# Rotary embedding: the exchange of rows done by transfers within SBUF instead of by a matmul

**Profile.** The page is one execution under the profiler, slowest core; times in us unless marked ns, Lnnn a source line. Parts: engine busy times, 40 slices in busy tenths (PEclk is TensorE's granted clock), DMA queues, the critical chain, the costliest instruction groups (busy, mean ns, idle before and its releaser), DMA issues. The chain is left out here.

```text
span 1299.1 us, 27195 instructions
## 1 busy us (share of the span) xinstructions
PE 1257.0 (97%) x10208; PEld 1217.9 (94%) x10208; DVE 875.5 (67%) x1457; ACT 708.3 (55%) x1221; POOL 403.9 (31%) x376
## 2 busy tenths in 40 slices
PE   8998879799999999999999999999999999999997
PEld 7988779799999999998999999999988999999997
DVE  6656667577777765666667777855766567777755
ACT  4654558445566654555544666644455445666642
POOL 2020100722333421130135643413620237434313
PEclk9999989999999999999999999999999999999999
DMA  7633344466465666554565466666444563666662
GB/s 249 191 114 114 98 130 130 130 194 184 157 190 185 189 184 188 156 160 131 149 191 165 132 193 184 186 188 187 131 146 130 167 191 115 181 192 192 181 185 89
DMA packets 60288, 212.70 MB, mean 164 GB/s; under 512 B 6688, under 2 KB 7968, under 8 KB 60064
## 3 DMA queue, kind: packets, MB, share of 16 engines
q1 hardware_dynamic: 60192, 211.39, 53.4%
HBM read 210.31 MB, written 1.05 MB: 163 GB/s over the span
## 5 line engine op out<-in xcount | busy, mean ns | idle before, releaser
L1337 DVE TENSOR_TENSOR wlo<-raw,whi 128x1024 fp32r<-128x1024 f32 (+1 forms) x400 | 494.8, 1238 | 267.0 <-ACT whi L697 262.6
L1022 PE MATMUL bank<-xhi,whi 128*128 128x256 f32 x2240 | 642.0, 287 | 13.7 <-DVE wlo L1337 12.0
L1023 PE MATMUL bank<-xlo,whi 128*128 128x256 f32 x2240 | 628.5, 281 | 0.0
L1024 PE MATMUL bank<-xhi,wlo 128*128 128x256 f32 x2240 | 628.4, 281 | 0.0
L697 ACT ACTIVATE whi<-raw 128x1024 fp32r<-128x1024 f32 (+1 forms) x400 | 415.5, 1040 | 155.9 <-PE bank L1024 150.8
L1022 PEld LDWEIGHTS bank<-xhi,whi 128*128 128x128 f32 x2240 | 427.0, 191 | 30.6 <-DVE wlo L1337 17.0
L1024 PEld LDWEIGHTS bank<-xhi,wlo 128*128 128x128 f32 x2240 | 424.7, 190 | 0.0
L1023 PEld LDWEIGHTS bank<-xlo,whi 128*128 128x128 f32 x2240 | 423.0, 189 | 0.6
L598 POOL TENSOR_TENSOR fprod<-ugate,uval 128x256 f32<-128x256 f32 x66 | 92.0, 1394 | 213.3 <-DVE uval L1683 207.7
L1022 PE MATMUL bank<-fhi,whi 128*128 128x256 f32 x528 | 148.7, 282 | 0.0
L1024 PE MATMUL bank<-fhi,wlo 128*128 128x256 f32 x528 | 148.4, 281 | 0.0
(11 more groups left out here) (202 smaller groups left out, 1311.6 us busy)
## 6 DMA issues: line engine op xcount, KB each, us to landing
raw<-in_w_win SPq DMA_DIRECT2D x140, 512.0 KB, 3.5
raw<-in_w_up SPq DMA_DIRECT2D x132, 512.0 KB, 3.6
raw<-in_w_down SPq DMA_DIRECT2D x48, 448.0 KB, 3.5
raw<-in_w_merge SPq DMA_DIRECT2D x32, 512.0 KB, 4.0
raw<-in_w_out SPq DMA_DIRECT2D x24, 512.0 KB, 3.5
raw<-in_w_down SPq DMA_DIRECT2D x24, 512.0 KB, 3.5
x<-in_x SPq DMA_DIRECT2D x4, 256.0 KB, 4.9
rgw<-in_rg_w SPq DMA_DIRECT2D x1, 1024.0 KB, 10.6
```

The source lines that it names most:

```text
L1022: pe.matmul(ps, whi[:, slot, w], hi, start=first, stop=False)
L1023: pe.matmul(ps, whi[:, slot, w], lo, start=False, stop=False)
L1024: return pe.matmul(ps, wlo[:, slot, w], hi, start=False, stop=last)
L1337: dve.tensor_tensor(wlo[:, n % RING, w], raw[:, n % RING, w], whi[:, n % RING, w].bitcast(f32), ALU.subtract) \
```

**Starting point.**

| | before |
|---|---|
| time, median of 3 | 1296.03 us |
| the profiled execution: time, span | 1300.93 us, 1299.1 us |
| TensorE matmul busy | 1257.0 us, 97% |
| VectorE busy | 875.5 us, 67% |
| ScalarE busy | 708.3 us, 55% |
| GpSimd busy | 403.9 us, 31% |
| mean granted TensorE clock | 0.988 |
| DMA packets, data | 60288, 212.70 MB |

**Computes.**

```python
def apply_partial_rope(t, cos, sin):
    tf = t.astype(jnp.float32)
    half = ROT_DIM // 2                       # 8
    x1, x2, rest = tf[..., :half], tf[..., half:ROT_DIM], tf[..., ROT_DIM:]
    c, s = cos[:, :, None, :], sin[:, :, None, :]
    out = jnp.concatenate([x1 * c - x2 * s, x2 * c + x1 * s, rest], axis=-1)
    return out.astype(t.dtype)

def hybrid_layer(x, cos, sin, w_in, ...):     # SEQ 256, D_MODEL 1024, float32
    proj = jnp.einsum('bsd,de->bse', x, w_in)
    u_pool, q, k, v, xc, gate_b, gate_c, gate_logits = jnp.split(proj, ...)
    o_a = multiscale_pool_mixer(u_pool, w_pool, pool_scale)
    q = apply_partial_rope(q.reshape(B, S, N_Q_HEADS, HEAD_DIM), cos, sin)   # 8 heads
    k = apply_partial_rope(k.reshape(B, S, N_KV_HEADS, HEAD_DIM), cos, sin)  # 2 heads
    o_b = sliding_window_gqa_sinks(q, k, v, sinks)
    o_c = short_gated_conv(xc, gate_b, gate_c, conv_w)
    ...
```

**Modification.** The exchange matrix and its ten matmuls go. SyncE instead issues four transfers for each of two groups of tiles in each layer, which copy 8 rows of each half of each head from the tile to the place of the other half in tiles that the gates use later (`GATE2` to `GATE2 + 4`). GpSimd clears these five tiles at the start of a layer, the sign moves into the frequencies, VectorE multiplies the copy by the sines in place, and ScalarE writes the first gate only when all five rotations are done. The rotations stood at units 2, 4, 5, 6 and 7 and now stand at units 5, 6, 8, 9 and 10.

```diff
     for l in range(LAYERS2):
         b = START[f"win2{l}"]
-        at(b + 2, "rope", l, 0)
         at(b + 3, "turn_v2", l)
-        for i in range(4):
-            at(b + 4 + i, "rope", l, 1 + i)
+        for i, n in enumerate((5, 6, 8, 9, 10)):
+            at(b + n, "rope", l, i)
@@ constants
-            c[head + half + i, CONST["swap"] + head + i] = -1.0
-            c[head + i, CONST["swap"] + head + half + i] = 1.0
             f = np.float32(500000.0) ** (-np.float32(2 * i) / np.float32(16))
-            for j in (i, half + i):
-                c[head + j, CONST["freq"]] = f
+            c[head + i, CONST["freq"]] = -f
+            c[head + half + i, CONST["freq"]] = f
@@ SyncE
+            def swap_rows(l, group, src, dst, tiles):
+                sp.wait_ge(swap_cleared, l + 1)
+                sp.wait_ge(copied, copies_before(l) + tiles)
+                for head in (0, HD):
+                    for a, b in ((0, ROTARY), (ROTARY, 0)):
+                        sp.dma_start(dst[head + b:head + b + ROTARY], src[head + a:head + a + ROTARY]).then_inc(swapped[group], 16)
...
                 for n in range(START[f"win2{l}"], START[f"wout2{l}"]):
+                    if n == START[f"win2{l}"] + 8:
+                        swap_rows(l, 0, u2[:, K2:Q2 + 1:2, :], u2[:, GATE2:GATE2 + 2, :], Q2 + 1)
+                    if n == START[f"win2{l}"] + 11:
+                        swap_rows(l, 1, u2[:, Q2 + 1:Q2 + 4, :], u2[:, GATE2 + 2:GATE2 + 5, :], Q2 + 4)
                     load(n)
@@ GpSimd
             for l in range(LAYERS2):
+                pool.memset(u2[:, GATE2:GATE2 + 5, :], 0.0).then_inc(swap_cleared, 1)
@@ ScalarE
+                        if t == 14:
+                            act.wait_ge(roped, 5 * (l + 1))
@@ TensorE
-            def step_rope(l, i):
-                u = MISC[("rope", l, i)]
-                tile = K2 if i == 0 else Q2 + i - 1
-                pe.wait_ge(copied, copies_before(l) + tile + 1)
-                wait(pe, misc_read, u)
-                pe.matmul(ps_misc[:, 0:S], swap, u2[:, tile, :], start=True, stop=True).then_inc(misc_done, 1)
@@ VectorE
             def step_rope(l, i):
-                dve.wait_ge(misc_done, MISC[("rope", l, i)] + 1)
-                t = u2[:, K2 if i == 0 else Q2 + i - 1, :]
-
-                wait(dve, roped, 5 * l + i)
-                dve.tensor_tensor(tmp[:, 3, :], ps_misc[:, 0:S], rope_cs[:, 1, :], ALU.mult).then_inc(misc_read, 1)
+                dve.wait_ge(swapped[0 if i < 2 else 1], 64 * (l + 1))
+                t, turned_rows = u2[:, K2 if i == 0 else Q2 + i - 1, :], u2[:, GATE2 + i, :]
+                link(dve.tensor_tensor(turned_rows, turned_rows, rope_cs[:, 1, :], ALU.mult))
                 link(dve.tensor_tensor(t, t, rope_cs[:, 0, :], ALU.mult))
-                dve.wait_ge(misc_read, MISC[("rope", l, i)] + 1)
-                dve.tensor_tensor(t, t, tmp[:, 3, :], ALU.add).then_inc(roped, 1)
+                dve.tensor_tensor(t, t, turned_rows, ALU.add).then_inc(roped, 1)
```

More of the change, by code:

```diff
@@ L98 @@
 NCOLS = _columns()
-CONST = {"ident": 0, "swap": P, "alibi": 2 * P, "slide": 5 * P, "count": 8 * P, "freq": 8 * P + 2 * S}
+CONST = {"ident": 0, "alibi": P, "slide": 4 * P, "count": 7 * P, "freq": 7 * P + 2 * S}
+ROTARY = 8
 NCONST = CONST["freq"] + 1
@@ L118, in constants @@
         c[(g % 2) * 64:(g % 2) * 64 + 64, col:col + S] = 1.0 / np.minimum(t + 1, w)
-    half = 8
+    half = ROTARY
     for head in (0, 64):
         for i in range(half):
-            c[head + half + i, CONST["swap"] + head + i] = -1.0
-            c[head + i, CONST["swap"] + head + half + i] = 1.0
             f = np.float32(500000.0) ** (-np.float32(2 * i) / np.float32(16))
-            for j in (i, half + i):
-                c[head + j, CONST["freq"]] = f
+            c[head + i, CONST["freq"]] = -f
+            c[head + half + i, CONST["freq"]] = f
     return c
@@ L267, in cst @@
             return const[:, CONST[name]:CONST[name] + n]
-        ident, swap = cst("ident", P), cst("swap", P)
+        ident = cst("ident", P)
         bank = [ctx.enter_context(nc.psum_tensor(f"bank{i}", [P, 512], f32)) for i in range(8)]
@@ L312, in build @@
         gconv, gconv_hi, gconv_lo = sem("gconv"), sem("gconv_hi"), sem("gconv_lo")
+        swap_cleared, swapped = sem("swap_cleared"), [sem("swapped0"), sem("swapped1")]
         stored = sem("stored")
@@ L381, in build @@
             for step in SLOTS[n]:
-                if step[0] in ("turn_v", "turn_v2", "rg_gates", "rope", "pool_mix", "diff_stats"):
+                if step[0] in ("turn_v", "turn_v2", "rg_gates", "pool_mix", "diff_stats"):
                     MISC[step] = len(MISC)
@@ L1220, in step_pool_mix @@
                 mm.then_inc(misc_done, 1)
-            STEPS = {"turn_v": step_turn_v, "turn_v2": step_turn_v2, "rope": step_rope, "scores": step_scores,
+            STEPS = {"turn_v": step_turn_v, "turn_v2": step_turn_v2, "scores": step_scores,
                      "weights": step_weights, "values": step_values, "diff_stats": step_diff_stats,
```

**Estimate beforehand.** TensorE was taken as the bound at the start of each later layer. From 1296.0 us, 4.9 saved and 4.0 of new waits gave 1295.1; predicted 1295.0 us, range 1290.5 to 1300.0.

**Outcome.** Change in run time: +0.97%.

The kernel became slower: 1309.43 us (median of 6 runs, 1305.45 to 1312.56) against 1296.23 us, ratio 1.0097, 95% interval 1.0062 to 1.0131, that is 8 to 17 us.

A forecast was written before the change was run, and what follows sets the result against it.

The forecast's parts named there:

- late clearing: Last layer: GpSimd clears five tiles after 927.1 us, holding transfers and weight load; about 1303 us; slower by over 0.5%: 0.09.
- The size of the saving: Later layers' starts: ten exchange matmuls removed, each costing TensorE 0.49 us, in all 4.9 us.
- the delay of VectorE: Where attention starts: moved rotations cost 1.3 us plus some 0.7 us of pooling overlap, a TensorE wait of 2.0 us a layer.
- 1296.0 - 4.9 + 4.0: Whole kernel: time before, less TensorE's saving, plus the new TensorE waits of both later layers, giving 1295.1 us.
- no slack in that first chain: First scores to transposes: TensorE already waits 0.3 us at a time for normalised probabilities, so VectorE's delay becomes a TensorE wait.
- The place: Last three rotations move from units 5, 6, 7 to 8, 9, 10, one right ahead of the first score's reduction.
- the rotations' length: Each rotation is three dependent VectorE operations of 0.42 us, about 1.3 us, and near 1 us each where GpSimd's pooling overlaps.
- The transfers themselves: Small transfers, issued in weight-queue gaps, have about three units, near 9 us, before VectorE wants them; no wait from the first group.

**Why the prediction was wrong.**

The prediction was 1295.0 us, about unchanged; the kernel took 1309.43 us, 1.0097 times the time before (1.0062 to 1.0131).

The main cause is a backlog of VectorE under GpSimd's pooling sums. At the start of each later layer VectorE, not TensorE, sets when the first head's probabilities are ready, so the TensorE time that the exchange matmuls gave free came back as part of one idle wait of 4.2 us in the first later layer and 3.9 us in the last, and the clock that TensorE was granted fell behind each (to 0.50 and 0.60 of full speed over a stretch of 4 us). With the pooling sums alone moved behind the first scores, the changed kernel took 1292.95 us (0.9988 of before) with a wait of 0.45 us, and the first later layer, taken from GpSimd's first `xlo` subtraction ahead of it to its first merge addition, went from 111.15 to 104.11 us against 106.50 before. In the last layer a late clearing came on top.

- **The size of the saving was right.** It was put at ten exchanges of 0.49 us, 4.9 us, from the spacing of matmul starts and not from the records' lengths. In the changed kernel TensorE reached the first head's probabilities 2.40 us sooner in the first later layer, 0.48 us an exchange; with the pooling moved away, that layer was 2.39 us shorter than before.
- **The step that failed: the saving was taken off and the delay of VectorE put on, as if they lay on one path ("1296.0 - 4.9 + 4.0").** They are two chains, and the end follows the later. Where TensorE already waits for VectorE, TensorE's saving counts for nothing there: it arrives 2.4 us sooner and waits those 2.4 us more. So the wait that was put at 2.0 us a layer was 4.2 and 3.9. Only VectorE's own shift counts. The forecast knew that there was "no slack in that first chain", which was the reason not to subtract. With exchange matmuls cut to one column (the other columns left with old values), nothing transferred and the rotations at the new place, the same part of the first later layer took 107.09 us, against 107.63 with whole matmuls.
- **VectorE's shift, put at 2.0 us a layer, was 1.6 us in the first later layer** (the transposes of the first head's probabilities stood 37.19 us after the layer's start against 35.56). The forecast's 2.0 us a layer, without the subtraction, would have given 1300 us. Its reason was only half seen. The place was blamed, and the rotations' length was taken over from before. But with the matmuls kept and the rotations at the new place the kernel took 1295.71 us. After the change all three operations of a rotation read both operands from SBUF, where before the first read one from PSUM: with GpSimd pooling, 0.95 us against 0.41 for that product, and 2.7 us a rotation against 1.7. With the one-column matmuls, whose product is still read from PSUM, the transposes stood 36.14 us after the layer's start.
- **A term was missing: the clock behind the wait.** In the 8 us after the idle 4.2 us the granted clock was 0.50 of full speed, then 0.68, and matmuls started 0.21 us apart instead of 0.11. From the transposes to the first merge addition the first later layer took 73.96 us against 70.94 before, so the clock cost 3.0 us there, and 1.7 in the last. With the wait filled by 16 matmuls whose result nobody reads the clock stayed at 1.00, the two layers became 3.3 and 1.7 us shorter, and the kernel took 1301.69 us. The Trainium skill, "TensorE: Matmul & The Clock Gate", section "The HAM clock gate", says that an idle array falls to 1.2 GHz. The trace agrees, with 0.50 of 2.4 GHz behind the wait.
- **The late clearing was real, but named only as an unlikely way to a slow kernel.** GpSimd cleared the five tiles at 926.8 us, the transfers were issued at 927.98, and the weight loads queued behind them: ScalarE then waited 3.2 us for one load. The transposes of the last layer came 4.05 us later than before, against 1.6 in the first. In a kernel with the same transfers and its rotations one to three units earlier, clearing ahead of the additions to x took 2.9 us off that layer, though the whole time didn't show it.
- **The transfers themselves were judged rightly.** Issued in 2.7 to 3.1 us for four, they made VectorE wait nowhere in the first later layer, even with the rotations one to three units earlier. In the last layer, with the rotations that early and the clearing late, VectorE waited 1.4 us for them once.

The sum by the runs: 1.6 us later probabilities and 3.0 us clock in the first later layer, 4.05 and 1.7 in the last, 10.4 us in all, of a measured 8 to 17. The difference to the 13.2 us of the medians was not traced. How much of the last layer's 4.05 us is clearing and how much is backlog was not measured at the rotations' new place. The kernel before was not run with its pooling moved; up to the first head's transposes its TensorE shows no wait over 0.3 us in the first later layer, so little could be gained there.

**What to carry to other kernels.**

Before a saving on the busiest engine is subtracted, look for the next point where that engine waits for another: up to there the saving only lengthens the wait, and the other engine's chain has to be summed by itself, with the operands where they will lie after the change and beside whatever runs at that time. Count an idle wait of some microseconds on TensorE for more than its length, and look at the granted clock behind it. A small transfer put into the queue of the weight loads must have all that it waits for ready early, or it holds the loads.

**What the runs showed of the hardware.**

- VectorE's operations on 128x256 elements took 0.42 us alone, and mostly 0.6 to 1.4 us beside GpSimd's pooling when both operands lay in SBUF. The same product with one operand in PSUM took 0.41 us beside it. The Trainium skill, "SBUF — State Buffer", section "Who interferes with whom", says that a VectorE instruction with two SBUF inputs contends with a GpSimd instruction that reads SBUF, and one with at most one SBUF input does not. The traces agree on both.
- GpSimd's own operations varied too: its first 64-row pooling operation took 1.59 us in the first later layer of the changed kernel and 0.80 in that of the kernel before. From its first to its last operation the pooling took 11.7 us and 11.6, so in sum GpSimd lost next to nothing against before.
- Rotations took 0.42 us an operation while SyncE was issuing transfers within SBUF (546.67 to 549.4 us in the changed kernel): the transfers did not slow VectorE.
- A fall of the clock followed a shorter wait too: with the rotations early, TensorE waited 2.6 us for weights, and the granted clock of the 4 us behind it was 0.63. The lines give the stretch, its length, the busy us (and the instructions) of TensorE's matmuls and weight loads, VectorE, ScalarE and GpSimd, then the granted clock, the DMA share and GB/s:

```profile
560.00:564.00 4.00, 1.40 (x12) 1.21 (x11) 3.97 (x4) 0.07 (x1) 2.49 (x3) 0.94 0.00 0
564.00:568.00 4.00, 4.00 (x23) 4.00 (x24) 2.52 (x10) 2.29 (x7) 0.00 (x0) 0.63 0.77 249
```
